# A hybrid decoder layer: where part one's second tile is chosen, and how its pair search is laid out

### What is the reference?

```python
q = (xn @ w_pq).reshape(B, L, 8, 2, 128)
s = einsum('blhpc,hpkc->blhpk', q, sub_keys)      # 8 heads x 2 halves x 128 keys
sv, si = top_k(s, 16)                             # the 16 best keys of each half
cand = sv[..., 0, :, None] + sv[..., 1, None, :]  # 16 x 16 sums of pairs
cv, ci = top_k(cand, 16)                          # the 16 best pairs of each head
experts = si0[ci // 16] * 128 + si1[ci % 16]
gates = softmax(cv)
y = sum_e gelu(expert_u[e] . xn) * gates[e] * expert_v[e]   # 128 experts a token
```

### Which lines change?

The stage `choose` of part one goes. The scores of its second tile are written to a free part of `y` (the place of tiles 2 and 3, which part two fills only after its projections), and its choice is done on VectorE inside part two's `project`: one of ten steps (`step`) after the convolution and the first dots of each of chunks 0 to 9, in a buffer (`hs`) that the stage no longer needs then. That stage has 64 slots in place of 34 (with the 32 of `choose` that makes 66 before), dealt over 32 steps: two ahead of the choice step of each chunk, two behind it, two beside each of the 8 jobs. `delta_rule` has 62 in place of 60. `by_dve` starts with `delta_rule`, so that all 64 slots of the projections are summed by TensorE. The pairs are searched over 80 sums in place of 256: 5 groups of 16, row a of the first half's keys with the first 16, 16, 8, 4 or 2 of the second's, which holds every pair that can be among the best 16; the index is split by shifts. ScalarE copies the scores tile by tile.

```diff
+GROUPS = 5
...
-        first = SHARE["score_own"] + SHARE["choose"]
-        last = first + SHARE["project"] + SHARE["delta_rule"] + SHARE["attention"] + SHARE["out_project"]
+        first = SHARE["score_own"] + SHARE["project"]
+        last = first + SHARE["delta_rule"] + SHARE["attention"] + SHARE["out_project"]
...
-SHARE = {"project": 34, "delta_rule": 60, "attention": 44, "out_project": 16, "score_and_choose": 40,
-         "score_own": 14, "choose": 32, "choose_last": 112}
+SHARE = {"score_own": 14, "project": 64, "delta_rule": 62, "attention": 44, "out_project": 16, "score_and_choose": 40,
+         "choose": 112}
...
+        choice = choice_of(t, hs[:].rearrange("p a b -> p (a b)")) if choice_of else None
...
-                mix.act(act, act_beats.get(c, 0))
+                mix.act(act, act_beats.get(("c", c), 0))
+                if choice and c in (3, 8):
+                    choice.exps(act, c // 5)
+                mix.act(act, act_beats.get(("d", c), 0))
...
-                mix.dve(dve, beats.get(c, 0))
+                mix.dve(dve, beats.get(("c", c), 0))
+                if choice and c < 10:
+                    choice.step(dve, c)
+                mix.dve(dve, beats.get(("d", c), 0))
...
-                mix.pe(pe, pe_beats.get(c, 0))
+                mix.pe(pe, pe_beats.get(("c", c), 0) + pe_beats.get(("d", c), 0))
...
-        for i in range(B):
-            ins = dve.tensor_tensor(self.cand[:, i, :, :], sv[:, 2 * i, :].unsqueeze(2).to_broadcast([P, K, K]),
-                                    sv[:, 2 * i + 1, :].unsqueeze(1).to_broadcast([P, K, K]), ALU.add)
+        for m in range(GROUPS):
+            a, n = (0, 1) if m == 0 else (1 << (m - 1), 1 << (m - 1))
+            w = K // n
+            ins = dve.tensor_tensor(self.cand[:, :, m * K:(m + 1) * K].rearrange("p h (a b) -> p h a b", a=n),
+                                    sv[:, 0::2, a:a + n].unsqueeze(3).to_broadcast([P, B, n, w]),
+                                    sv[:, 1::2, 0:w].unsqueeze(2).to_broadcast([P, B, n, w]), ALU.add)
...
-        dve.tensor_scalar(self.ab[:, 0, :, :], self.ci[:], 4, None, ALU.logical_shift_right)
-        self.link(dve.tensor_scalar(self.ab[:, 1, :, :], self.ci[:], 15, None, ALU.bitwise_and))
+        a, b, low, shift = self.ab[:, 0, :, :], self.ab[:, 1, :, :], self.low[:], self.shift[:]
+        dve.tensor_scalar(low, self.ci[:], 15, 16, ALU.bitwise_and, ALU.bitwise_or)
+        self.link(dve.tensor_scalar(shift, self.ci[:], 4, None, ALU.logical_shift_right))
+        self.link(dve.tensor_scalar(shift, shift, -1.0, 5.0, ALU.mult, ALU.add))
+        self.link(dve.tensor_tensor(a, low, shift, ALU.logical_shift_right))
+        self.link(dve.tensor_tensor(b, a, shift, ALU.logical_shift_left))
+        self.link(dve.tensor_tensor(b, b, low, ALU.bitwise_xor))
+        self.link(dve.tensor_scalar(b, b, 15, None, ALU.bitwise_and))
         self.link(dve.tensor_copy(self.abf[:], self.ab[:]))
...
+    def step(self, dve, n):
+
+        g, n = n // 5, n % 5
+        if n < 2:
+            self.halves(dve, g, n)
+        elif n == 2:
+            self.pairs(dve, g)
+        else:
+            self.sub_keys(dve, n - 3)
+        if n == 4:
+            self.rows(dve, g)
...
-                    act.activation(scores[:, :, j, :], bank[:, 4 + j % 2, 0:N * P].rearrange("p (a b) -> p a b", a=N),
-                                   ACT.Copy).then_inc(s["sc_s"], 1)
+                    for i2 in range(N):
+                        ev = act.activation(scores[i2][:, j, :], bank[:, 4 + j % 2, i2 * P:(i2 + 1) * P], ACT.Copy)
+                    ev.then_inc(s["sc_s"], 1)
...
-                choose(nc, cst, scores, idx, gates, mix, 2 * part + 1, spread(list(range(10)), SHARE["choose_last" if part else "choose"]))
+                if part:
+                    choose(nc, cst, scores, idx, gates, mix, 2 * part + 1, spread(list(range(10)), SHARE["choose"]))
```

More of the change, by code:

```diff
@@ L303, in rows, with project @@
     return bass.AP(tensor=ap.tensor, offset=ap.offset, ap=[[0, n]] + [list(x) for x in ap.ap])
-SHARE = {"project": 34, "delta_rule": 60, "attention": 44, "out_project": 16, "score_and_choose": 40,
-         "score_own": 14, "choose": 32, "choose_last": 112}
-def project(nc, dram, cst, keep, W, mix, part, beats):
+SHARE = {"score_own": 14, "project": 64, "delta_rule": 62, "attention": 44, "out_project": 16, "score_and_choose": 40,
+         "choose": 112}
+def project(nc, dram, cst, keep, W, mix, part, beats, choice_of=None):
     with ExitStack() as ctx:
@@ L398, in _ @@
             link = chain(dve, s["dch"])
+            if choice:
+                choice.start(dve)
             if part == 0:
@@ L1315, with __init__ @@
 class Choice:
-    def __init__(self, t, cst, scores, idx, gates, tt):
+    def __init__(self, t, cst, scores, idx, gates, tt, scratch=None):
         K, B = TOPK, 4
@@ L1359, in halves @@
         B, b = self.B, part * self.B
-        self.top16(dve, [self.scores[:, self.tt % 2, 2 * B * g + b + i, :] for i in range(B)],
-                   [self.left[:, i, :] for i in range(B)],
+        self.top16(dve, [self.scores[:, 2 * B * g + b + i, :] for i in range(B)],
+                   [self.cleft[:, i, :] for i in range(B)],
                    [self.sv[:, b + i, :] for i in range(B)], [self.si[:, b + i, :] for i in range(B)])
@@ L1367, in pairs @@
         dve.tensor_copy(self.sif[:], self.si[:])
-        for i in range(B):
-            ins = dve.tensor_tensor(self.cand[:, i, :, :], sv[:, 2 * i, :].unsqueeze(2).to_broadcast([P, K, K]),
-                                    sv[:, 2 * i + 1, :].unsqueeze(1).to_broadcast([P, K, K]), ALU.add)
+        for m in range(GROUPS):
[4 more added lines that the diff above has]
+                                    sv[:, 1::2, 0:w].unsqueeze(2).to_broadcast([P, B, n, w]), ALU.add)
         self.link(ins)
-        self.top16(dve, [self.cand[:, i, :, :].rearrange("p a b -> p (a b)") for i in range(B)],
-                   [self.cleft[:, i, :] for i in range(B)],
+        self.top16(dve, [self.cand[:, i, :] for i in range(B)],
+                   [self.cleft[:, i, 0:GROUPS * K] for i in range(B)],
                    [self.cv[:, i, :] for i in range(B)], [self.ci[:, i, :] for i in range(B)])
@@ L1424, in score_and_choose @@
         s = {n: t.sem("e_" + n) for n in names}
-        choice = Choice(t, cst, scores, idx, gates, xt[0])
+        choice = Choice(t, cst, scores[0], idx, gates, xt[0])
         turns = [(xnT[:, 4 * g:4 * g + 4, P * i:P * (i + 1)], [xn[:, xt[i], P * (4 * g + k):P * (4 * g + k + 1)] for k in range(4)])
@@ L1529, in choose @@
         t = Tools(nc, ctx)
-        choice = Choice(t, cst, scores, idx, gates, tt)
+        choice = Choice(t, cst, scores[1], idx, gates, tt)
         upto = lambda a, b: sum(beats.get(k, 0) for k in range(a, b))
@@ L1739, in layer @@
                             W.place(nc, blocks)
-                            project(nc, dram, cst, keep, W, mix, part, spread(list(range(QC + 8)), n["project"]))
+                            steps = [(k, c) for c in range(QC) for k in "cd"] + [("r", m) for m in range(8)]
+                            project(nc, dram, cst, keep, W, mix, part, spread(steps, n["project"]),
+                                    (lambda t, room: Choice(t, cst, later, idx, gates, 1, room)) if part else None)
                         steps = [("n", c) for c in range(8)] if part else []
@@ L1749, in layer @@
                     out_project(nc, dram, cst, y, h1, W, mix, part, spread(list(range(8)), n["out_project"]))
-                    scores = Tools(nc, sel).sb("scores", [P, 2, 2 * H, KEYS])
+                    half = Tools(nc, sel).sb("scores", [P, 2 if part else 1, 2 * H, KEYS])
+                    later = y[:, 2:4, :].rearrange("p a b -> p (a b)").rearrange("p (m c) -> p m c", c=KEYS)
+                    scores = [half[:, 0, :, :], half[:, 1, :, :] if part else later]
                     own = part == 0
```

15 lines of the change are left out of this document (9 added, 6 removed).

### What does the profiler show before the change?

How to read it: one execution, slowest core, us unless ns; L and a number is a source line. 1 busy time by engine, 2 the same in 40 slices (tenths; PEclk the granted TensorE clock), 3 DMA queues, 4 the chain that set the end, 5 groups by cost and what they waited for, 6 DMA issues and landing times. The chain is left out here.

```text
span 2136.6 us, 19888 instructions
## 1 busy us (share of the span) xinstructions
PE 1611.5 (75%) x6163; PEld 995.9 (47%) x6163; DVE 1319.5 (62%) x2884; ACT 597.3 (28%) x1620; POOL 662.1 (31%) x526
## 2 busy tenths in 40 slices
PE   8878856898567866869458779867877757877777
PEld 6668735675224653658235457522333323333332
DVE  4246644128995856998586467987667534555554
ACT  2211232112233714242447422322323201111111
POOL 0000000003242434343243244433444354455550
PEclk9959975699888987989777889988999979999999
DMA  4200000236797978676678789879999989999997
GB/s 166 75 1 1 1 31 0 88 130 242 306 384 286 367 296 336 238 294 229 234 259 312 285 362 396 322 309 422 406 421 406 377 366 420 421 421 420 420 421 291
DMA packets 88210, 596.28 MB, mean 279 GB/s; under 512 B 11268, under 2 KB 14468, under 8 KB 16952
## 3 DMA queue, kind: packets, MB, share of 16 engines
q0 software_dynamic: 73728, 536.90, 62.2%
q1 hardware_dynamic: 13240, 57.46, 7.4%
q10 hardware_dynamic: 1152, 0.81, 0.1%
HBM read 593.04 MB, written 2.10 MB: 279 GB/s over the span
## 5 line engine op out<-in xcount | busy, mean ns | idle before, releaser
L197 POOL DMA_INDIRECT ring<-in_expert_uv,idx x352 | 461.9, 1312 | 1231.1 <-DVE gates L1405 506.4
L288 PE MATMUL acc<-ring,diag 128*128 128x512 f32 x1056 | 534.3, 658 | 167.2 <-ACT diag L271 144.0
L240 DVE CUSTOM_DVE_ANT_0 ring<-ring,y 128x1024 f32<-128x1024 f32 x352 | 419.0, 1222 | 114.4 <-DMA ring<-in_expert_uv,idx 112.7
L288 PEld LDWEIGHTS acc<-ring,diag 128*128 128x128 f32 x1056 | 213.9, 211 | 448.4 <-issue 447.4
L1660 PE MATMUL acc<-big_ring,big_diag 128*128 128x512 f32 x640 | 309.8, 641 | 104.6 <-ACT big_diag L1647 104.6
L1624 DVE CUSTOM_DVE_ANT_0 big_ring<-big_ring,y 128x1024 f32<-128x1024 f32 x160 | 195.8, 1225 | 187.2 <-DMA big_ring<-in_expert_uv,stage 187.2
L1660 PEld LDWEIGHTS acc<-big_ring,big_diag 128*128 128x128 f32 x640 | 127.5, 204 | 286.9 <-issue 150.2
L1605 POOL DMA_INDIRECT big_ring<-in_expert_uv,stage x160 | 195.9, 1224 | 179.9 <-PE acc L1660 148.2
L262 ACT ACTIVATE acts<-dots 128x2 f32<-128x2 f32 x176 | 35.6, 202 | 469.7 <-DVE dots L240 423.4
L1459 PE MATMUL key_banks<-xnT,w_blocks 128*128 128x256 f32 x512 | 119.3, 388 | 1.6 <-DVE xnT L1503 1.6
L217 DVE SCALAR_TENSOR_TENSOR h<-ring,weights,h 128x1024 f32<-128x1024 f32 x88 | 112.8, 1282 | 12.3 <-ACT weights L265 6.9
(11 more groups left out here) (284 smaller groups left out, 1955.0 us busy)
## 6 DMA issues: line engine op xcount, KB each, us to landing
w_blocks<-in_w_in SPq DMA_DIRECT2D x18, 1024.0 KB, 6.8
w_blocks<-in_w_pq SPq DMA_DIRECT2D x16, 1024.0 KB, 6.7
w_blocks<-in_w_out SPq DMA_DIRECT2D x8, 1024.0 KB, 6.8
ring<-in_expert_uv,idx POOLq DMA_INDIRECT x352, 10.5
big_ring<-in_expert_uv,stage POOLq DMA_INDIRECT x160, 27.5
h<-in_x SPq DMA_DIRECT2D x4, 512.0 KB, 5.6
keysT<-in_keysT SPq DMA_DIRECT2D x2, 1024.0 KB, 4.8
out<-h SPq DMA_DIRECT2D x4, 512.0 KB, 3.1
```

What stands on the lines that cost most here:

```text
L197: pool.indirect_dma_start(self.ring[:, k, :], None, self.uv, row).then_inc(self.full[k], 16)
L240: dve.tensor_tensor_reduce(out=self.ring[:, k, 0:D], in0=self.ring[:, k, 0:D], in1=self.xn[:, tt, :], scale=1.0, scalar=0.0, op0=ALU.mult, ...
L288: mm = pe.matmul(self.acc[:, a * 512:(a + 1) * 512], self.diag[:, m % DRING, :], self.ring[:, k, D + a * 512:D + (a + 1) * 512], start=ins ...
```

### What were the times without the change?

| what | value |
|---|---|
| median of 3 runs | 2142.85 us |
| profiled execution, its own time | 2138.4 us |
| its span | 2136.6 us |
| mean granted TensorE clock | 0.866 |
| TensorE busy | 1611.5 us (75%) |
| VectorE busy | 1319.5 us (62%) |
| ScalarE busy | 597.3 us (28%) |
| GpSimd busy | 662.1 us (31%) |
| moved by DMA | 596.28 MB, 279 GB/s over the span |
| gathers of rows | 536.90 MB, 62.2% of the 16 DMA engines |

### Did it help?

The edit saved 1.6% of the run time.

The changed kernel takes 2107.97 us (median of 4 runs, 2105.29 to 2112.02) against 2143.09 (4 runs): a ratio of 0.984, with a 95% interval of 0.9823 to 0.9858. The forecast of 2121 lies 13 above it and the range of 2104 to 2142 holds it; the gain is 35 us where 22 were foretold.

The account below looks back on a forecast made before the run. No engine is full throughout; VectorE bounds `choose`, gathers the last choice. Scoring -5.8, projections -11.1, `delta_rule` +3.6, part two's scoring -5.8, last choice -1 sum to -20.1; from the profiled 2138.4, scaled to the median, 2121 us, range 2104 to 2142.

Parts of the forecast that it names:

- The price of the search: In `pairs`: 80 sums take it from 10.19 to 7.3 us, 2.9 saved a group, between 1.7 and 3.3.
- Part one's scoring: Stage of part one: gathers start 2.9 us earlier and the second group's `pairs` save 2.9 more, -5.8.
- part two's: Scoring stage of part two: both groups' `pairs` lie where VectorE is full or alone, -5.8 us (or -2.9).
- The first convolution: Opening of part two's projections: it begins 21.2 us after the barrier, kept as before.
- The cycle: Each chunk of part two's projections: 4.9 us for ScalarE, then 3.5 and 3.5 for TensorE, 11.9 in all.
- The cross-check: Part two's projections: TensorE busy 189 of 228.6 us, 83%, just what part two's scoring reaches.
- The slow rival: Part two's projections: granted clock falls to 0.76, +40 us, 2158 in all; chance 0.10.
- the projections: Part two's projections with the choice inside: 228.6 us against 239.7, -11.1; bounds 222 and 240.
- The wait for the last block: Among the eight jobs of part two's projections: TensorE waits 5 us (0 to 12) for the last weights.
- The two `pairs`: In part two's projections: two chunks take 13.7 us each, the others 11.9.
- Rows landing late: In part two's projections: 3 us for late rows where three limits are this close.
- two more slots: In `delta_rule`: two dots and one sum by VectorE, +3.6 us (0, or 7.7).

Follow-up runs that it names:

- the run: The changed kernel with 60 slots in `delta_rule` as before and the two others given to the last choice stage (114): 2110.81 us, ratio 0.9866.

### Why was the prediction right or wrong?

**What held.** The price of the search: 7.11 for 7.3, a `top16` at 4.20 for 4.20. Part one's scoring (-6.2 for -5.8) and part two's (-5.1 for -5.8). The first convolution 20.3 after the barrier for 21.2. The cycle: 4.9 for ScalarE, 3.5 and 3.5 for TensorE gave 11.9; it was 12.07, with the stall of 1.5 in the same place. The cross-check against part two's scoring (83%) was loose: TensorE reached 185.24 of 215.20, 86%. Leaving out the choice showed it hidden. The slow rival fell: the granted clock was 1.00 in every stretch of 15 or 25 us from 575 on. A table load was followed by Gelu 1.29 later, here too, and the cycle is 12.07. The Trainium skill, "ScalarE: Activation LUTs", What ACT_TABLE_LOAD costs, has a drain of about 1.38 us on top of each switch; an estimate from that figure makes the cycle 14.8. The measurement decides.

**Luck in the total.** The range held the time, but two of its terms lay outside their own bounds: the projections took 215.2 where 222 was the least, and `delta_rule` +10.9 where 7.7 was the most. They cancel in part, and attention's 4.3 were in no term.

**Mis-sized: the projections, -24.5 for -11.1.** Four entries of that sum, by the rows after:
- The wait for the last block, taken as 5 (0 to 12), was 0. I had read 22.2 as the block's own landing time and counted only how much later it is wanted (17.0 after its issue, 17.5 foretold). But the landing depends on what else is under way: VectorE's sums beside the jobs brought it back (24.0), the kernel before lost it without them (6.7), and one kernel without them had 25.5.
- The two `pairs`, taken as 1.8 each over the cycle, cost 0: VectorE's chunk of 13.5 stands between ones of 11.6 and 10.2, and TensorE kept its pace. With 256 sums (16.6) the delay came.
- Rows landing late, taken as 3, cost 0, at a DMA share of 0.98.
- The start was 0.9 shorter and the first cycle 10.5, not 11.9 (584.89 - 574.41 of the first copy), since no Silu precedes it. The last two jobs, on the narrower block, took 5.8 instead of 6.9. Against these, ten cycles were 0.17 longer each. All together make 14.4 of the 13.4; one microsecond the other way has no place.

**Missed: how `delta_rule` opens.** The prediction priced two more slots at 3.6 (2 to 4.3 by the run) and had nothing for the hand-over. Before, 2 of the 4 slots over were VectorE's; with all sums on TensorE four are left to it, between the small matmuls on which the norm waits: 4.0.

**Not forecast: attention, -4.3.** Its slots and its work are the same. What differs is when the clock is high:

```profile
1135.90:1165.90 30.00, 27.43 (x91) 15.56 (x89) 21.69 (x38) 22.39 (x44) 10.30 (x9) 0.73 0.91 331
```

```profile
1116.60:1146.60 30.00, 24.95 (x109) 15.15 (x107) 21.53 (x40) 22.59 (x47) 13.78 (x10) 0.97 0.91 343
```

At the same distance from the stage's start the granted clock was 0.73 before and 0.97 after, means over its two levels of 1.2 and 2.4 GHz. The Trainium skill, "TensorE: Matmul & The Clock Gate", Part 1, has the clock depend on how busy the array has been; here nearly the same work, at the same place of the stage, ran at either mean, so these rows neither confirm nor contradict it. Over the whole stage the means are close (0.77 and 0.78), but the lead is won in that stretch. The same Gelu, before and after:

```profile
1146.54 0.20 ACT L262 ACTIVATE acts<-dots 128x2 f32<-128x2 f32 x1
...
1174.63 0.20 ACT L262 ACTIVATE acts<-dots 128x2 f32<-128x2 f32 x1
```

```profile
1126.32 0.20 ACT L265 ACTIVATE acts<-dots 128x2 f32<-128x2 f32 x1
...
1150.37 0.20 ACT L265 ACTIVATE acts<-dots 128x2 f32<-128x2 f32 x1
```

From the stage's start these are 115.6 and 143.7 before, 114.7 and 138.8 after: 0.9 ahead, then 5.0. Seven profiled executions had the short stage (176.1 to 177.7), among them the changed kernel's both times, and a granted clock of 0.96 to 0.98 in the same 30 us; five had 180.7 to 181.4, the kernel before among them, and 0.73 or 0.74. The two left, with other slots or other sums by VectorE, had 179.3 and 180.3 at 0.89. The runs do not show what decides it, since kernels with the same slots from there on fell on either side. It gives and takes 4 us of every comparison here.

Gains and losses together: the projections gave 13 more than foretold, attention 4 and the last choice 2, and `delta_rule` took 7 back.

### What carries over to other kernels?

When work of one engine is moved beside a stage that another engine paces, write down the cycle of each engine for one step of that stage, with the order on each queue; it was right to 2% here, and the hidden work cost nothing while its longest step ran 1.5 over that cycle, but did at 4.6 over: look at the longest step and not only at the mean. Before a transfer's landing time is used as a constant, look at what is under way beside it: the same block took from 6.3 to 25.6 us. And count what a stage leaves unfinished on the queues of the next one; who carries those slots was worth 4 to 8 us.

### What did the runs show of the hardware?

- Eight-wide maximum, index and replacement on VectorE grow with the width, though by less than in proportion: four sets took 4.20 us at 80, 5.20 at 128 and 7.87 at 256.
- A load of 704 KB in narrow pieces beside gathers of 8 KB rows landed in 6.3 to 13.2 us in eight executions in which TensorE did all or nearly all sums around it, in 25.5 in a ninth, and in 22.2 to 25.6 in the five where VectorE did half of them.
- Gathers, weights, TensorE and VectorE ran side by side for 100 us at a DMA share of 1.01 and TensorE busy 99.89: 419 GB/s cost TensorE nothing that shows in those 100 us.
- After a pause of TensorE of 2.96 or 3.29 us in the chunks the granted clock fell between its levels of 2.4 and 1.2 GHz, to a mean of 0.68 over the next eight sums, which took 5.37 us for 3.67; after one of 3.76 it stayed at 1.00.
- In the attention stage, with its pauses, the granted clock had one of two patterns, from kernel to kernel, worth 4 us of 180, in twelve of fourteen profiled executions; the one kernel profiled twice had the same both times.
